# One activation table for three norms, and the two halves of an MLP's way down added to x separately

## What was changed

Three calls ask for the table set `natural_log_exp_and_others` on ScalarE: ahead of `w_o`, of `gla_o` and of `down2b`. In the second half of each MLP's way down, the half kept in `mg` is multiplied by the gate and added to `xr` in the even units (two units make one tile of x); in the odd units the other half is multiplied and added from its PSUM bank. The addition of the halves to each other falls away. In the odd units the bank is freed behind this one operation, and `dn_d`, for which the squares wait, is counted up by the operation itself instead of by the drain behind it.

```diff
--- before.py
+++ after.py
@@ -952,21 +952,23 @@
                 for k in range(4):
                     split_lo(dve, ph, it, k)
                     beside(it, k)
-                    if k % 2 == 0:
-                        continue
                     o = k // 2
                     at = bass.ds(it * 2 + o, 1)
                     m = mg[:, at, :].rearrange("p a t -> p (a t)")
+                    x = xr[:, at, :].rearrange("p a t -> p (a t)")
+                    g = mod[:, bass.ds(it * 2 + gate + o, 1)]
+                    if k % 2 == 0:
+                        if half_b:
+                            dve.scalar_tensor_tensor(x, m, g, x, ALU.mult, ALU.add)
+                            dve.drain()
+                        continue
                     wait_unit(dve, ph, it, k)
                     if not half_b:
                         dve.tensor_copy(m, bank(ph, o)[:])
                         dve.drain().then_inc(freed(ph, o), 1)
                     else:
-                        x = xr[:, at, :].rearrange("p a t -> p (a t)")
-                        dve.tensor_tensor(m, m, bank(ph, o)[:], ALU.add)
+                        dve.scalar_tensor_tensor(x, bank(ph, o)[:], g, x, ALU.mult, ALU.add).then_inc(N2["dn_d"], 1)
                         dve.drain().then_inc(freed(ph, o), 1)
-                        dve.scalar_tensor_tensor(x, m, mod[:, bass.ds(it * 2 + gate + o, 1)], x, ALU.mult, ALU.add)
-                        dve.drain().then_inc(N2["dn_d"], 1)
             run(dve, 4, step, peel_last, **peel)
 
         def out_hi(act, ph, square, before=lambda: None):
@@ -1473,14 +1475,16 @@
                     dve.tensor_tensor(uc[:, :, 1, :], xc[:, 0:KT - 1, :], uc[:, :, 0, :].bitcast(f32), ALU.subtract)
                     dve.tensor_tensor(ucz[:, 1, :], xc[:, KT - 1, :], ucz[:, 0, :].bitcast(f32), ALU.subtract)
                     dve.drain().then_inc(G["uc_l"], 1)
-                if u % 2:
-                    o = u // 2
-                    m, x = mg[:, o, :], xr[:, o, :]
+                o = u // 2
+                x, g = xr[:, o, :], mod[:, 40 + o:41 + o]
+                if u % 2 == 0:
+                    dve.scalar_tensor_tensor(x, mg[:, o, :], g, x, ALU.mult, ALU.add)
+                    dve.drain()
+                else:
                     wait_unit(dve, "down1b", u // 4, u % 4)
-                    dve.tensor_tensor(m, m, bank("down1b", u % 4 // 2)[:], ALU.add)
+                    dve.scalar_tensor_tensor(x, bank("down1b", u % 4 // 2)[:], g, x, ALU.mult, ALU.add
+                                             ).then_inc(N2["dn_d"], 1)
                     dve.drain().then_inc(freed("down1b", u % 4 // 2), 1)
-                    dve.scalar_tensor_tensor(x, m, mod[:, 40 + o:41 + o], x, ALU.mult, ALU.add)
-                    dve.drain().then_inc(N2["dn_d"], 1)
             lo_part(dve, GLA0 + 3, 0)
             dve.wait_ge(G["wa2_h"], 1)
             dve.scalar_tensor_tensor(wa2[:], wa2[:].bitcast(f32), rests[:, 1:2], wa2f[:], ALU.mult, ALU.add)
@@ -1998,6 +2002,7 @@
                     act.wait_ge(sem_, j + (before + 1))
                     (square or norm.square)(act, j, half)
                 return go
+            act.preload_act_table_set("natural_log_exp_and_others")
             w_o_hi(act, "w_o", ready_square(norm_b, N2["wo_d"], 0))
             norm_b.act(act, first=KT)
             mlp_up_act(act, "up1a", 0)
```

## The computation

```python
def rms_norm(x, w):
    xf = x.astype(jnp.float32)
    y = xf * lax.rsqrt(jnp.mean(xf * xf, axis=-1, keepdims=True) + EPS)
    return (y * w.astype(jnp.float32)).astype(x.dtype)
...
        x = x + gate1 * mix
        u2 = rms_norm(x, ln2[i]) * (1.0 + scale2) + shift2
        hid = jnp.square(jax.nn.relu(u2 @ w_up[i]))
        x = x + gate2 * (hid @ w_down[i])
    return rms_norm(x, final_norm)
...
        h_lat = h_lat + mod_l[2] * o_lat
        h_lat = h_lat + mod_l[5] * sqrelu_mlp(modulate(rmsnorm(h_lat, norm2_g[i]), mod_l[3], mod_l[4]),
                                              mlp_w1[i], mlp_w2[i])
...
    return rmsnorm(h_lat, final_g)
```

## Where the time went without the edit

| | before |
|---|---|
| median of three runs | 1823.2 us (1820.61 to 1825.49) |
| the profiled execution's own time | 1825.57 us |
| span in the profile | 1823.9 us |
| PE busy | 1765.4 us (97%) |
| DVE busy | 1064.6 us (58%) |
| ACT busy | 798.7 us (44%) |
| chain that ended last | PE 92%, DVE 3%, ACT 2%, DVEq 1%, DMA 1% |

### One profiled run, no edit

The page is one execution under the profiler, slowest core; times in us unless marked ns, Lnnn a source line. Parts: engine busy times, 40 slices in busy tenths (PEclk is TensorE's granted clock), DMA queues, the critical chain, the costliest instruction groups (busy, mean ns, idle before and its releaser), DMA issues.

```text
span 1823.9 us, 24912 instructions
## 1 busy us (share of the span) xinstructions
PE 1765.4 (97%) x8482; PEld 1454.7 (80%) x8482; DVE 1064.6 (58%) x1492; ACT 798.7 (44%) x1144; POOL 238.8 (13%) x312
## 2 busy tenths in 40 slices
PE   6889999999999999989999999999999899999997
PEld 4667888787888888868888888888988688888885
DVE  3677777776436766548855665786656353323333
ACT  4366666665322222355423543564433365215421
POOL 0011111111001120022111225211110200000001
PEclk8899999999999999999999999999999999999998
DMA  9143333333436564326655563111121223333331
GB/s 301 48 145 111 114 106 115 111 106 115 151 116 194 185 191 131 115 68 205 199 173 173 186 220 118 58 47 47 37 80 58 93 81 101 95 103 92 97 99 58
DMA packets 70511, 220.84 MB, mean 121 GB/s; under 512 B 8992, under 2 KB 17312, under 8 KB 70432
## 3 DMA queue, kind: packets, MB, share of 16 engines
q1 hardware_dynamic: 51664, 160.73, 28.1%
q0 software_dynamic: 17632, 56.83, 9.9%
q10 hardware_dynamic: 1136, 2.23, 0.4%
HBM read 217.52 MB, written 2.23 MB: 120 GB/s over the span
## 4 chain that ended last, share of the span: by engine, by line
PE 92%; DVE 3%; ACT 2%; DVEq 1%; DMA 1%; issue 0%; ACTq 0%; SPq 0%
PE bank L394 24%; PE bank L396 24%; PE bank L395 24%; PE bank L1037 2%; PE bank L1039 2%; PE bank L1038 2%; PE bank L425 1%; PE bank L426 1%; PE bank L615 1%; PE bank L427 1%; PE bank L1088 1%; PE bank L1089 1%; PE bank L1090 1%; PE bank L619 1%; PE bank L1320 1%; PE bank L622 1%
## 5 line engine op out<-in xcount | busy, mean ns | idle before, releaser
L369 ACT ACTIVATE whi<-wraw 128x1024 fp32r<-128x1024 f32 x280 | 295.8, 1058 | 429.2 <-PE bank L396 347.5
L394 PE MATMUL bank<-uhi,whi 128*128 128x512 f32 x1212 | 479.0, 395 | 2.1 <-DVE wlo L380 2.1
L396 PE MATMUL bank<-uhi,wlo 128*128 128x512 f32 x1212 | 472.0, 389 | 0.0
L395 PE MATMUL bank<-ulo,whi 128*128 128x512 f32 x1212 | 471.6, 389 | 0.0
L380 DVE TENSOR_TENSOR wlo<-wraw,whi 128x1024 fp32r<-128x1024 f32 x280 | 351.4, 1256 | 200.3 <-ACT whi L369 180.3
L394 PEld LDWEIGHTS bank<-uhi,whi 128*128 128x128 f32 x1212 | 227.8, 188 | 50.3 <-DVE wlo L380 2.6
L395 PEld LDWEIGHTS bank<-ulo,whi 128*128 128x128 f32 x1212 | 227.7, 188 | 47.9 <-issue 1.7
L396 PEld LDWEIGHTS bank<-uhi,wlo 128*128 128x128 f32 x1212 | 227.5, 188 | 47.7
L394 PE MATMUL bank<-vhi,whi 128*128 128x512 f32 x664 | 259.1, 390 | 0.0
L396 PE MATMUL bank<-vhi,wlo 128*128 128x512 f32 x664 | 258.4, 389 | 0.0
L395 PE MATMUL bank<-vlo,whi 128*128 128x512 f32 x664 | 258.3, 389 | 0.0
(11 more groups left out here) (362 smaller groups left out, 2265.2 us busy)
## 6 DMA issues: line engine op xcount, KB each, us to landing
wraw<-in_units SPq DMA_DIRECT2D x280, 512.0 KB, 3.6
aring<-in_ada POOLq DMA_DIRECT2D x160, 256.0 KB, 3.8
slab<-in_ada SPq DMA_DIRECT2D x32, 256.0 KB, 7.1
es<-decay_rows POOLq DMA_DIRECT2D x32, 256.0 KB, 4.3
eac<-decay_rows POOLq DMA_DIRECT2D x32, 128.0 KB, 2.9
x<-in_xT SPq DMA_DIRECT2D x2, 1024.0 KB, 8.9
xr<-in_xT ACTq DMA_DIRECT2D x1, 2048.0 KB, 12.0
outT<-xr SPq DMA_DIRECT2D x8, 256.0 KB, 2.1
```

What stands on the lines that cost most here:

```text
L369: act.activation(whi[:, at % SLOTS, :], wraw[:, at % RAW, :], ACT.Copy).then_inc(w_hi, 1)
L394: pe.matmul(out, wh, rhs_hi(k), start=first and k == 0, stop=False)
L395: pe.matmul(out, wh, rhs_lo(k), start=False, stop=False)
L396: mm = pe.matmul(out, wl, rhs_hi(k), start=False, stop=last and k == KT - 1)
```

## On the chip

The kernel needs nearly the same time, 0.3% less.

The changed kernel takes 1818.97 us (median of 20 runs, 1817.12 to 1820.37), the kernel before 1824.88 us in 20 runs (1820.61 to 1826.42). The ratio is 0.997 with a 95% interval of 0.9963 to 0.9976: faster by 5.9 us by the medians, by 4.4 to 6.8 us by the interval. The profiled execution took 1819.93 us, with a span of 1818.3 us, 5.6 us less than the span before.

A forecast was written before the change was run, and what follows sets the result against it. The prediction took TensorE to bound the kernel, but VectorE and ScalarE to carry the chain at the norms. Gains of 4.2 us (tables) and 0.8 us (additions) sum to 5.0 us, giving 1818.2 us; it predicted 1818.0, between 1814.5 and 1820.8.

The forecast's parts named there:

- Within 0.3%: Whole kernel: the changed kernel's time lies within 0.3% of the kernel before; chance 0.54.
- faster by over 0.3%: Whole kernel: the changed kernel is faster by over 0.3%, below 1817.7 us; chance 0.43.
- Exp's table load: In each of three norms: this load stands alone in the chain of waits, so all 1.28 us go.
- Ln's load: In each of three norms: it runs beside the matmul that sums the squares, so only about 0.1 us is gained.
- The additions: At the very end, add and multiply-add become one operation, saving 0.81 us; elsewhere VectorE's work hides or nothing is counted.
- a load were put in again for the last norm: Last norm, behind the loop: a table load put in again would take 1.4 us of the gain back.
- early loads that hold up the weight splits: Ahead of weight splits TensorE waits for: early loads delay them and old loads stay, 3.8 us more, 1827.0 us; slower 0.03.
- the gain of a norm: In each of three norms: one shared table loaded early saves 1.4 us, 4.2 us for three.

## Looking back

### Why the prediction held, and the term that it left out

The forecast was 1818.0 us with a range of 1814.5 to 1820.8. It was worked out as a gain of 5.0 us on the 1823.2 us known then, which gives 1818.2 us. The measured time is 1818.97 us, inside the range; the measured gain is 5.9 us (0.997, 0.9963 to 0.9976), in the profile 5.6 us. "Within 0.3%" had a little more chance than "faster by over 0.3%"; the ratio came out at that border. That the time lies within 1 us of the forecast is in part luck: in 20 runs the kernel before took 1824.88 us, 1.7 us more than in the three runs that were known, and the gain was 0.9 us larger than forecast, so two misses offset each other in part.

**Main cause: Exp's table load no longer stands in the chain of the three norms, 3 x 1.28 = 3.8 us.** With such a load alone put back between Ln and Exp, the kernel took 1822.93 us instead of 1818.97, and Exp started 2.04 us behind Ln instead of 0.76. The Trainium skill, ScalarE: Activation LUTs, What ACT_TABLE_LOAD costs, states 1283 ns for a load, and the trace agrees: 1283 ns in all groups. The same section counts a drain on top, 2.66 us a switch. No run here shows that as an added cost: the drain between Ln and Exp is there with and without the load, and Exp moved by 1.28 us, the load alone.

**The two loads of a norm were not worth the same.** The forecast gave 0.1 us a norm to Ln's load, since it ran beside the matmul that sums the squares. This held. With the one load asked for behind the last square, beside that matmul, the kernel took 1818.89 us, as fast as with the early load, and the way from the last tile of x to the next product was 7.26 us against 7.17. Whoever counts six loads removed at full length gets 7.7 us. With the three early loads alone and the way down as before, the kernel took 1820.04 us, 4.9 us less. In its trace the three norms are shorter by 4.1 us in all (1.39, 1.37 and 1.35), and 1.0 us more is the term that the forecast left out (below).

**The additions.** The forecast for adding the two halves to x separately was 0.8 us at the end and nothing elsewhere. With these additions alone and the tables as before, the kernel took 1823.05 us (ratio 0.9985 to 1.0005), too near to before for the timing to show it; its trace shows 0.88 us less (13.42 us from the last product's first reader to the end, 14.30 before), and 645.57 us against 645.48 in the stretch with the first MLP, so nothing there.

**The feared losses did not come.** The forecast named 1.4 us that would be lost if a load were put in again for the last norm, behind the loop of the way down. No load is left in that norm. It also named early loads that hold up the weight splits ahead of TensorE. Up to the last tile of x behind `w_o`, with one early load in it, the changed kernel took 0.05 us more than before; in the stretch up to the last product, with another in it, 0.14 us more, for which the clock (below) leaves another reason.

**The term left out: how long TensorE runs at the lower clock after the pause.** The forecast took the gain of a norm to be the shorter wait and nothing more. TensorE pauses from the matmul that sums the squares to the first product behind the norm. The stretch from the first product behind the first of these norms to the next norm has the same products in all six profiles, but falls into two groups:

| kernel | TensorE's pause ahead of it, us | stretch, us |
|---|---|---|
| before | 5.95 | 645.48 |
| before, with the two separate additions alone | 5.95 | 645.57 |
| changed, Exp's load put back | 5.86 | 645.58 |
| changed | 4.57 | 644.64 |
| before, with the three early loads alone | 4.57 | 644.52 |
| changed, each load behind the last square | 4.67 | 644.55 |

The difference lies at the start of the stretch: ScalarE's first reading of a finished bank comes 12.84 us behind the first product in the kernel before and 11.98 us behind it in the changed kernel.

```profile
805.71 0.77 PE L425 MATMUL bank<-uhi,whi 128*128 128x512 f32 x1 [5.95 <-DVE ulo L526]
818.55 0.60 ACT L919 ACTIVATE r<-bank 128x512 f32<-128x512 f32 x1 [2.71 <-PE bank L427]
...
804.38 0.77 PE L425 MATMUL bank<-uhi,whi 128*128 128x512 f32 x1 [4.57 <-DVE ulo L526]
816.36 0.60 ACT L919 ACTIVATE r<-bank 128x512 f32<-128x512 f32 x1 [1.84 <-PE bank L427]
```

The busy time by stretches shows why (stretch in us, its length, busy us and instructions of PE, PEld, DVE, ACT and POOL, then the granted clock as a share of the full one, DMA share and GB/s). The kernel before, whose first product starts at 805.71 us:

```profile
803.00:806.00 3.00, 0.29 (x1) 0.32 (x2) 2.02 (x4) 2.68 (x4) 0.00 (x0) 0.65 0.00 0
806.00:808.00 2.00, 2.00 (x6) 1.52 (x6) 1.71 (x4) 2.00 (x4) 0.00 (x0) 0.50 0.00 0
808.00:810.00 2.00, 2.00 (x6) 1.62 (x5) 1.88 (x4) 2.00 (x4) 0.00 (x0) 0.50 0.03 8
810.00:812.00 2.00, 2.00 (x8) 1.58 (x8) 1.75 (x3) 2.00 (x4) 0.00 (x0) 0.81 0.00 0
```

The changed kernel, whose first product starts at 804.38 us:

```profile
803.00:806.00 3.00, 1.62 (x4) 1.37 (x5) 2.35 (x4) 3.00 (x5) 0.00 (x0) 0.68 0.00 0
806.00:808.00 2.00, 2.00 (x7) 1.53 (x7) 1.70 (x4) 2.00 (x4) 0.00 (x0) 0.62 0.00 0
```

0.50 is 1.2 GHz and 1.00 is 2.4 GHz. A mean of 0.81 over 2 us means 0.76 us at the lower level, so before the clock rose at about 810.8 us, 5.1 us behind the first product; in the changed kernel (0.62, 1.52 us at the lower level) at about 807.5 us, 3.1 us behind it. Some 2 us less at half speed are some 1 us of products, and the stretch is 0.84 us shorter. This term is seen in six profiles, three of each kind: 5.0 to 5.2 us at the lower clock behind the first product with a long pause, 2.9 to 3.1 us with a short one. Nor is it a matter of the profiled executions alone: over the whole execution, pauses included, the mean granted clock was 0.985 to 0.988 in the 20 runs of the changed kernel and 0.983 to 0.985 in 23 of 24 runs of the kernel before.

Behind the second of these norms (the one behind the GLA) the pause also shrank by 1.4 us, but there the clock rose 2.9 to 3.3 us behind the first product in all six profiles, whatever the pause, and the stretch up to the last product stayed between 349.83 and 350.01 us. The rows tell the two places apart. The kernel before, whose first product starts at 1459.73 us, and then the changed kernel, whose first product starts at 1456.18 us:

```profile
1454.00:1456.00 2.00, 0.00 (x0) 0.00 (x0) 0.00 (x0) 1.93 (x3) 0.00 (x0) 0.96 0.00 0
...
1462.00:1464.00 2.00, 2.00 (x9) 1.64 (x8) 1.88 (x4) 2.00 (x4) 0.00 (x0) 0.83 0.00 0
...
1456.00:1458.00 2.00, 1.82 (x4) 1.50 (x5) 1.88 (x4) 2.00 (x4) 0.00 (x0) 0.51 0.00 0
1458.00:1460.00 2.00, 2.00 (x7) 1.60 (x6) 1.70 (x4) 2.00 (x4) 0.00 (x0) 0.64 0.00 0
```

Before, the clock stayed at the lower level for 6.8 us at both norms; in the changed kernel it stayed there for 3.4 us at both. But TensorE loses only what of this falls behind its first product. In the kernel before, at the first norm, the clock fell 4.1 us into the pause, and 1.8 of the 6.8 us were idle time anyway; at the second it fell 2.1 us into the pause, and 3.9 of them were. In the changed kernel it fell 4.3 and 4.4 us into the pause, close ahead of the first product both times. So at the second norm nothing was to be won: behind its first product the clock stayed low for 3.0 us before and for 3.3 us after, and these 0.3 us at half speed fit the 0.14 us that the stretch behind it grew. Why the clock fell at these times stays open, and so does whether a shorter pause by itself brings the shorter time at the lower clock: with each load behind the last square the pause at the second norm was short too (4.67 us), yet the clock fell 0.9 us into it and stayed low for 6.8 us.

The profile's 5.6 us are then: 3.84 Exp's loads, 0.3 Ln's, about 0.85 the addition, 0.84 the clock at one norm, less some 0.2 us from the stretches ahead of the first norm and behind the second.

### What to carry to other kernels

Before a table load is counted as a gain, look at what runs beside it: one that overlapped the matmul that its activation waits for cost a tenth of a microsecond here, one between two dependent activations its whole length of 1.28 us. Two functions that follow each other in a chain should come from one set; in this kernel it did not have to be loaded early, only beside a wait that was there anyway. Small changes in a long kernel are read more sharply from the same stretch in two traces than from the whole time: up to the last tile of x behind `w_o` the kernel before and the one with the additions alone have the same instructions, and their profiles differ there by 2.3 us (797.16 and 794.90 us).

### What the runs showed of the hardware that had not been expected

A pause of TensorE that was 1.4 us shorter (4.57 us instead of 5.95) gave back 0.84 us more than itself behind one norm, as TensorE then ran 3.1 us instead of 5.1 us at the granted clock of 0.50, and nothing more behind another with the same pauses. The whole time at the lower clock went from 6.8 to 3.4 us at both places; what it was worth hung on how much of it had passed while TensorE stood idle (1.8 us at the one, 3.9 us at the other, in the kernel before).
